# In the last stage, every fourth addition of x1 is made by POOL instead of DVE

### Which function is being tuned?

```
def rms_norm(x, w):
    xf = x.astype(jnp.float32)
    y = xf * lax.rsqrt(jnp.mean(xf * xf, axis=-1, keepdims=True) + NORM_EPS)
    return (y * w.astype(jnp.float32)).astype(x.dtype)
...
    y = expert_choice_ffn(h, p['w_router'][l], p['w_gate_e'][l], p['w_up_e'][l], p['w_down_e'][l])
    return x + gt2 * rms_norm(y, p['norm_post_ffn'][l])
```

### Which lines change?

POOL makes the addition for n = 3, 7, 11, 15 and 19, the last tile of each batch from the third on. In POOL's stream it stands behind the factors of the batch that ends with this tile, and ahead of the factors of the next. POOL waits for the tile's multiplication (`s_m`) and raises a new semaphore, `made_by_pool`. DVE goes on to the next tile without this addition. ACT's store of such a tile waits for the new semaphore, and the others count `s_o` without these tiles.

```diff
+        s_op = M.sem("made_by_pool")
...
                     pool.tensor_tensor(rs_fin[:, a:z], rs_fin[:, a:z], K.neghalf[:, 0:z - a], ALU.pow).then_inc(s_r, 1)
+                    if z % 4 == 0:
+                        pool.wait_ge(K.s_x1, 16 * NT)
+                        pool.wait_ge(s_m, z)
+                        pool.tensor_tensor(o_tile(z - 1), o_tile(z - 1), kept_x1(K, ORDER[z - 1]), ALU.add).then_inc(s_op, 1)
...
-                    act.wait_ge(s_o, n + 1)
+                    if n % 4 == 3:
+                        act.wait_ge(s_op, n // 4 + 1)
+                    else:
+                        act.wait_ge(s_o, n // 4 * 3 + n % 4 + 1)
...
+                    if n % 4 == 3:
+                        continue
                     dve.wait_ge(s_m, n + 1)
                     dve.tensor_tensor(o_tile(n), o_tile(n), kept_x1(K, t), ALU.add).then_inc(s_o, 1)
```

### Where does the old version spend its time?

The page is one execution under the profiler, slowest core; times in us unless marked ns, Lnnn a source line. Parts: engine busy times, 40 slices in busy tenths (PEclk is TensorE's granted clock), DMA queues, the critical chain, the costliest instruction groups (busy, mean ns, idle before and its releaser), DMA issues. The chain is left out here.

```text
span 3629.0 us, 58054 instructions
## 1 busy us (share of the span) xinstructions
PE 3349.1 (92%) x21824; PEld 2839.7 (78%) x21824; DVE 2200.8 (61%) x4005; ACT 1608.5 (44%) x2478; POOL 734.5 (20%) x825
## 2 busy tenths in 40 slices
PE   7999999989899999899999379999999999999992
PEld 5777777667677777687777278999999999999992
DVE  3654555445688888565555656555555555555556
ACT  3666666443444444344454133444444444444443
POOL 1111111340244334133333102111111111111102
PEclk9999999999999999999999589999999999999996
DMA  7535434557555454466665445555555555555577
GB/s 229 171 127 164 162 115 154 172 170 213 159 158 159 146 163 135 148 219 207 213 226 174 163 157 169 168 171 171 172 168 168 168 168 168 171 171 171 168 246 281
DMA packets 539860, 635.18 MB, mean 175 GB/s; under 512 B 82496, under 2 KB 420512, under 8 KB 539680
## 3 DMA queue, kind: packets, MB, share of 16 engines
q1 hardware_dynamic: 491472, 485.78, 41.8%
q0 software_dynamic: 41344, 136.38, 11.8%
q10 hardware_dynamic: 6864, 10.60, 0.8%
HBM read 506.81 MB, written 125.86 MB: 174 GB/s over the span
## 5 line engine op out<-in xcount | busy, mean ns | idle before, releaser
L2831 DVE TENSOR_TENSOR moe_w_lo<-c_w_raw,moe_w_hi 128x2048 fp32r<-128x2048 f32 x192 | 449.0, 2339 | 369.1 <-ACT moe_w_hi L2762 369.1
L110 PE MATMUL moe_pg<-c_x_hi,moe_w_hi 128*128 128x320 f32 x2048 | 636.3, 311 | 11.2 <-DVE moe_w_lo L2831 8.9
L112 PE MATMUL moe_pg<-c_x_hi,moe_w_lo 128*128 128x320 f32 x2048 | 634.5, 310 | 0.0
L111 PE MATMUL moe_pg<-c_x_lo,moe_w_hi 128*128 128x320 f32 x2048 | 634.5, 310 | 0.0
L2762 ACT CAST moe_w_hi<-c_w_raw 128x2048 fp32r<-128x2048 f32 x192 | 364.1, 1896 | 147.0 <-DMA c_w_raw<-in_w_gate_e_dram 74.1
L110 PEld LDWEIGHTS moe_pg<-c_x_hi,moe_w_hi 128*128 128x128 f32 x2048 | 386.1, 189 | 12.6 <-DVE moe_w_lo L2831 9.1
L111 PEld LDWEIGHTS moe_pg<-c_x_lo,moe_w_hi 128*128 128x128 f32 x2048 | 386.0, 188 | 0.6
L112 PEld LDWEIGHTS moe_pg<-c_x_hi,moe_w_lo 128*128 128x128 f32 x2048 | 386.0, 188 | 0.0
L110 PE MATMUL gla_pd<-gla_h_hi,gla_w_hi 128*128 128x512 f32 x640 | 261.5, 409 | 27.2 <-DVE gla_h_lo L1229 24.3
L112 PE MATMUL gla_pd<-gla_h_hi,gla_w_lo 128*128 128x512 f32 x640 | 252.4, 394 | 0.0
L111 PE MATMUL gla_pd<-gla_h_lo,gla_w_hi 128*128 128x512 f32 x640 | 252.3, 394 | 0.0
(11 more groups left out here) (388 smaller groups left out, 7390.2 us busy)
## 6 DMA issues: line engine op xcount, KB each, us to landing
c_w_raw<-in_w_gate_e_dram SPq DMA_DIRECT2D x64, 1024.0 KB, 4.8
c_w_raw<-in_w_up_e_dram SPq DMA_DIRECT2D x64, 1024.0 KB, 4.8
c_w_raw<-in_w_down_e_dram SPq DMA_DIRECT2D x64, 1024.0 KB, 4.9
c_w_raw<-in_w_in_dram SPq DMA_DIRECT2D x80, 512.0 KB, 3.9
c_w_raw<-in_w_in_dram SPq DMA_DIRECT2D x35, 1024.0 KB
scratch_gate<-gla_sg POOLq DMA_DIRECT2D x80, 256.0 KB, 2.4
mix_sg<-scratch_gate SPq DMA_DIRECT2D x40, 512.0 KB, 5.8
c_h_raw<-scratch_hT SPq DMA_DIRECT2D x37, 512.0 KB, 6.5
```

Source lines behind the costliest of these rows:

```text
L110: pe.matmul(out, w_hi, x_hi, start=start, stop=False)
L111: pe.matmul(out, w_hi, x_lo, start=False, stop=False)
L112: return pe.matmul(out, w_lo, x_hi, start=False, stop=stop)
L2831: dve.tensor_tensor(w_lo[:, m % 2], w_raw[:, m % 2], w_hi[:, m % 2].bitcast(F32), ALU.subtract).then_inc(s_wlo, 1)
```

### What were the times without the change?

| what | value |
|---|---|
| median of three runs | 3629.0 us (3628.6 to 3629.69) |
| the profiled execution, its own time | 3630.81 us |
| its span, first to last instruction | 3629.0 us |
| busy over the whole span | PE 92%, DVE 61%, ACT 44%, POOL 20% |
| last stage, from the first load of `y` to the end | 3569.51 to 3629.0 us |
| DVE's 20 multiplications in it | the first starts at 3575.49 us, the last at 3623.35 us |

### What happened to the run time?

Change in run time: +0.34%.

The kernel with the change takes 3641.44 us in the median of seven runs (3638.76 to 3647.9), beside 3628.6 us for the kernel before (seven runs, 3626.22 to 3629.69). The ratio is 1.0034, with a 95% interval of 1.0025 to 1.0044: slower by 0.34%, or 12.3 us. The profiled execution took 3642.71 us and has a span of 3640.9 us. The forecast was 3641.3 us.

A forecast was written before the change was run, and what follows sets the result against it. The prediction took DVE to bound the last stage. Four places at 11.1 us and the last tile at 1.2 us made 12.3 us, so 3629.0 + 12.3 = 3641.3 us, with a range from 3638.0 to 3648.0 us.

The forecast's parts named there:

- The bound: Last stage: DVE, by its timeline, sets the pace at 2.455 us a tile, without a pause.
- both signs: Last stage: factors ready 0.30 us before DVE's multiplication of tile 4; transfers at 420 GB/s, share 1.03.
- first rival: Last stage: POOL's additions lie beside DVE, 4.6 us less, last tile 1.2 us more, 3625.6 us; 4 in 100.
- The four places: Behind tiles 3, 7, 11, 15: DVE waits for POOL's addition and factors, 2.77 us late each, 11.1 us together.
- The price of mean and power: POOL's factors behind each addition: 0.22 and 1.03 us undisturbed; this stage's 0.64 and 1.93 would add 5.3 us.
- The last tile: Tile 19, multiplication start to addition end: 3.76 us instead of 2.54, 1.2 us more.
- nothing else moves then: Behind the last tile's addition: its store stays as it is and nothing further changes; put at nothing.
- What else was costed at nothing: Last stage: ACT's waits for POOL's additions, SP's loads, output buffers and the x1 wait add no time.
- The row of 11.57 us: A DVE subtraction of 2048 columns among POOL's additions took 11.57 us; read as a sign that overlap costs DVE time.
- The second rival: Last stage: factors cost POOL 0.64 and 1.93 us by themselves, 17.6 us more, 3646.6 us; 11 in 100.
- The third: Last stage: transfers are the bound and swallow the delay, only the last tile's 1.2 us left, 3630.2 us; 3 in 100.
- the last, that the additions don't move: Last stage: the five additions don't move to POOL at all, 3629.0 us; 1 in 100.

The follow-up runs named there:

- e4: The change with the five additions left out altogether, so the output lacks x1 in five tiles; ratio 0.9990 to the kernel before.
- e1: The change with each POOL addition moved behind the next batch's factors, and tile 19's behind the loop; ratio 1.0019 to the kernel before.
- e3: The kernel before, all additions on DVE, but POOL waits for the multiplications of tiles 3, 7, 11, 15 before the next factors; ratio 1.0010.
- e2: The change with tile 19's addition left on DVE; ratio 1.0031 to the kernel before.
- e6: The kernel before, with POOL waiting for the last addition and clearing one column; last addition to span end 4.59 us instead of 3.11, single run.
- e7: As e4, but factors from tile 4 on made for two tiles at a time; tile 3's to tile 19's multiplication 35.44 us instead of 38.77, single run.

### Why was the prediction right?

**The bound.** That DVE sets the pace of the stage was right for the kernel before, but by little: e4 shows that without the five additions it gains 0.5 us over 16 tiles before the factors in fours and the loads hold it up. The prediction had read both signs, the factors ready only 0.30 us ahead of tile 4 and the transfers' share of 1.03 at 420 GB/s. But it put the transfers aside, because DVE had no wait on them, and its first rival still counts all of 4.6 us. For a change that takes work from DVE, these were the rows that bound the gain.

**The four places.** This is the step that carries the result, and it held term by term. Forecast from the end of one multiplication to the start of the next: 0.09 + 2.39 + 0.09 + 0.22 + 0.09 + 1.03 + 0.04 = 3.95 us. Measured: 0.14 (3583.75 to 3583.89), 2.35, 0.08, 0.19, 0.09, 1.02 and 0.04, that is 3.91 us. Four tiles take 12.53 to 12.56 us (forecast 12.595), and A grows by 10.90 us (forecast 11.1). e1 shows that it is the place ahead of the factors: with the additions behind them the four pauses of 3.9 us go.

**The price of mean and power.** The choice of the undisturbed 0.22 and 1.03 us over the stage's own 0.64 and 1.93 us, worth 5.3 us, was right. The change's own rows have 0.19 and 1.02 us, and e3 shows the reason directly: the mean ends 0.06 us behind DVE's addition and takes 1.22 us, as long as that addition. The Trainium skill's page "SBUF — State Buffer", section "Who interferes with whom", says that a DVE instruction with two SBUF inputs contends with a GpSimd instruction that reads SBUF. This row agrees with it, and so do the 2.03 us by which POOL's addition held DVE's in e1.

**The last tile.** Forecast 3.76 us instead of 2.54, measured 3.76. Its store stays as it was, as forecast (2.6 us from issue to landing in both kernels). What failed is the half sentence behind it, that nothing else moves then, a term put at nothing: C grew by 1.38 us, which e2 and e6 trace to POOL's finishing last. The sum within the stage is thus 10.90 + 1.22 + 1.38 = 13.5 us where 12.3 was forecast. That the ratio gives 12.3 us, exactly the forecast, is luck: the medians differ by 12.8 us, the interval reaches from 9 to 16 us, and the forecast lacked a term of 1.4 us.

**What else was costed at nothing** stayed so. ACT's waits for POOL's additions delayed no sum that POOL needed: POOL's mean follows its addition after 0.08 us, without a wait for ACT.

**The rivals.** The first one, additions beside DVE, was priced at 3625.6 us, and e1, which makes it possible, shows it to be wrong in its size and sign: +6.9 us. Its 4.6 us from the four places could not have been had either: a removed addition gives DVE 1.25 us (2.455 - 1.20 in e1), more than the 1.14 taken, but POOL's addition takes 2.03 back, and without POOL's addition (e4) only 0.5 us are left. The row of 11.57 us in the earlier trace rows, read there as a warning, was the right one to read. It says even more than the prediction took from it, with POOL's timeline of the kernel before beside it (L2742 are two additions, L2745 two multiplications):

```profile
2210.71 5.24 POOL L2742 TENSOR_TENSOR c_gate<-c_gate,c_x 128x1024 f32<-128x1024 f32 x2
2215.41 5.12 POOL L2745 TENSOR_TENSOR c_gate<-c_gate,c_x 128x1024 f32<-128x1024 f32 x2
```

POOL worked without a gap until 2215.41 + 5.12 = 2220.53 us. DVE's subtraction, begun at 2211.12, ended 2.16 us behind that, at 2222.69; undisturbed it takes 2.29 us (at 3551.92).

The second rival falls with the change's own rows (0.19, 1.02 and 2.34 to 2.35 us) and with e3. The third falls with A itself, since the delay was not swallowed, and the last, that the additions don't move, with POOL's new rows. No run points to a version that gives additions to POOL and is faster than the kernel before: what e4 and e7 gain needs additions that cost nothing.

### What carries over to other kernels?

Work that is given to a second engine has a place in that engine's stream. Look first at what stands behind it there, and who waits for that: an addition of 2.35 us ahead of 1.3 us of small work stopped the faster engine for 3.91 us, four times. Then ask whether the two can run at once at all. A row in which a small operation ends with another engine's, or an operation that takes several times its usual time, is a sign before any run that they can't. And before work is taken from the busiest engine, look for the next bound: here a gain of 4.6 us on paper was 0.5 us.

### What was not expected of the hardware?

The end of the span depends on which engine finishes last. With POOL as the last to work, 4.43 to 4.49 us pass from its last operation to the end (the change, e1, e6), and from DVE's last operation it is 3.09 to 3.35 us in the other kernels with whole stores (before, e2, e3, e4, e7). It is not the last store, which lands 2.6 us after its issue before and after the change. The trace shows no operation there that would account for it, so what happens in this time stays open.
